# Ranking blocks later and in another order, and the sum for hn moved from GpSimd to VectorE

## The diff under test

Block 4 is ranked third instead of fourth. The ranking of the last six blocks begins at tile 2 instead of tile -9, still 17 tiles for each. The batches of the dense blocks start and spread otherwise. `sparse_by` asks for 45 tenths a tile up to tile 1 (42), 42 for tiles 2 to 21 (33), 32 for 22 to 103 (33, 35 and 43), 43 to 122 and 50 to 127. The sum hn = hi + lo is one VectorE instruction instead of two of GpSimd. The scratch `part` lies elsewhere, and the third ranked block's scores are loaded at tile 4.

```diff
-RANKED = (0, 1, 2, 4, 5, 6, 3, 7)
+RANKED = (0, 1, 4, 2, 5, 6, 3, 7)
...
-RANK_AT, RANK_TILES = -9, 17
-HOT_AT, HOT_TILES = (28, 54, 79, 101), (20, 20, 18, 17)
+RANK_AT, RANK_TILES = 2, 17
+HOT_AT, HOT_TILES = (24, 55, 80, 106), (26, 22, 22, 16)
 SIDE_AT, SIDE_TILES = 26, 74
...
-        tenths += 42 if t < 2 else 33 if t < 30 else 35 if t < 93 else 43 if t < 118 else 39
+        tenths += 45 if t < RANK_AT else 42 if t < 22 else 32 if t < 104 else 43 if t < 123 else 50
...
-    part = [at(f"s6_part{s}", [P, P], F32, F0 + 62 * KB + 512 * s) for s in range(4)]
+    part = [at(f"s6_part{s}", [P, P], F32, R0 + 62 * KB + 512 * s) for s in range(4)]
...
                 for i in range(MADE_PICKS, len(RANKED)):
-                    if n == (UR - QT if i == MADE_PICKS else UR if i == MADE_PICKS + 1 else rank_tile(i - 2, 24) + UR):
-                        if i == MADE_PICKS + 1:
-                            sp.wait_ge(hn_ready, 2)
+                    if n == (UR if i < MADE_PICKS + 2 else rank_tile(i - 2, 24) + UR):
+                        if i == MADE_PICKS:
+                            sp.wait_ge(hn_ready, 1)
...
-            for n in range(2):
-                ks = slice(n * DC // 2, (n + 1) * DC // 2)
-                pool.tensor_tensor(hn[:, ks, :], m.hn_hi[:, 1, ks, :].bitcast(F32), m.hn_lo[:, 1, ks, :].bitcast(F32), ALU.add)\
-                    .then_inc(hn_ready, 1)
             pool.wait_ge(h_turned, SPARSE)
...
-            pe.wait_ge(hn_ready, 2)
+            pe.wait_ge(hn_ready, 1)
...
+            dve.tensor_tensor(hn[:, :, :], m.hn_hi[:, 1, :, :].bitcast(F32), m.hn_lo[:, 1, :, :].bitcast(F32), ALU.add)\
+               .then_inc(hn_ready, 1)
             for t in range(2):
                 dve.tensor_copy(count[:, :, t], m.iota[:, 0:TOPK])
                 dve.tensor_copy(iota2[:, :, t], m.iota[:, :])
             dve.drain()
             for x in range(24, 32):
-                if x == 25:
-                    dve.wait_ge(hn_ready, 1)
                 ranking(0, x)
```

## The program it belongs to

```python
def _peer(h, wq, keys1, keys2, u_tab, v_tab):
    q = (h @ wq).reshape(nb, L, PEER_HEADS, PEER_DKEY)
    s1 = jnp.einsum('blhd,kd->blhk', q[..., :PEER_HALF], keys1)
    s2 = jnp.einsum('blhd,kd->blhk', q[..., PEER_HALF:], keys2)
    v1, i1 = lax.top_k(s1, PEER_TOPK)
    v2, i2 = lax.top_k(s2, PEER_TOPK)
    cand = (v1[..., :, None] + v2[..., None, :]).reshape(nb, L, PEER_HEADS, -1)
    sc, ci = lax.top_k(cand, PEER_TOPK)
    e = (jnp.take_along_axis(i1, ci // PEER_TOPK, axis=-1) * PEER_KEYS
         + jnp.take_along_axis(i2, ci % PEER_TOPK, axis=-1))
    w = jax.nn.softmax(sc, axis=-1)
    ...
        u_sel = u_tab[ex]
        act = jax.nn.gelu(jnp.einsum('td,tjd->tj', hx, u_sel), approximate=False)
        return jnp.einsum('tj,tjd->td', wx * act, v_tab[ex])
```

## Baseline

| what | value |
|---|---|
| time, median of 3 | 3112.34 us (3111.55 to 3122.75) |
| profiled execution | 3111.55 us, span 3109.8 us |
| TensorE busy | 2909.7 us (94%) |
| VectorE busy | 2275.1 us (73%) |
| ScalarE busy | 843.8 us |
| GpSimd busy | 1248.5 us |
| DMA moved | 919.80 MB, mean 296 GB/s |
| granted TensorE clock | 0.960 mean |
| matmuls of the dense first phase (L1591) | 2304 in 144 tiles, 1010.1 us busy, first at 940.1 us |
| products with u rows (L1999) | 512, first at 957.2 us, last at 2095.2 us |

### Profiler output for the unedited kernel

The page is one execution under the profiler, slowest core; times in us unless marked ns, Lnnn a source line. Parts: engine busy times, 40 slices in busy tenths (PEclk is TensorE's granted clock), DMA queues, the critical chain, the costliest instruction groups (busy, mean ns, idle before and its releaser), DMA issues.

```text
span 3109.8 us, 31544 instructions
## 1 busy us (share of the span) xinstructions
PE 2909.7 (94%) x10300; PEld 1573.9 (51%) x10300; DVE 2275.1 (73%) x4446; ACT 843.8 (27%) x1692; POOL 1248.5 (40%) x1103
## 2 busy tenths in 40 slices
PE   7899999889789999899999999997999999999996
PEld 3455777667575544454454454543444444444442
DVE  4798355551677999999989987875676766766777
ACT  3112443321211111366465574850000000000003
POOL 0111111012234444444444444445554555655652
PEclk9999899889899999999999999998999999999998
DMA  4442111023237999999999999999999999999995
GB/s 179 175 158 73 62 29 34 27 82 129 74 108 313 380 409 379 347 382 374 379 382 366 364 373 411 400 416 402 404 403 406 398 405 404 395 405 402 399 402 202
DMA packets 287037, 919.80 MB, mean 296 GB/s; under 512 B 26016, under 2 KB 75424, under 8 KB 279456
## 3 DMA queue, kind: packets, MB, share of 16 engines
q0 software_dynamic: 147456, 536.94, 44.3%
q1 hardware_dynamic: 100784, 301.75, 25.8%
q10 hardware_dynamic: 38640, 79.18, 6.6%
HBM read 830.21 MB, written 87.56 MB: 295 GB/s over the span
## 4 chain that ended last, share of the span: by engine, by line
PE 24%; DMA 22%; DVE 13%; POOL 7%; issue 3%; ACT 1%; another core or an unknown queue 0%; DVEq 0%; ACTq 0%; SPq 0%; POOLq 0%
DMA s_slot<-in_v,s_row 19%; PE s_pu L1591 19%; POOL s_slot L1542 7%; DVE s_slot L1999 6%; PE s_pw L1628 2%; PE s_py L1638 2%; DVE s_hB L2013 2%; DMA s_slot<-in_u,s_row 1%; DMA s_gr<-s_g 1%; DVE s_eq L1908 0%; ACT y L1847 0%; DVE s_eq L1899 0%; DVE s_eq L1904 0%; DVE s_count L2025 0%
## 5 line engine op out<-in xcount | busy, mean ns | idle before, releaser
L1591 PE MATMUL s_pu<-s_hn,s_ut 128*128 128x512 f32 x2304 | 1010.1, 595 | 0.0
L2013 DVE SCALAR_TENSOR_TENSOR s_hB<-s_slot,s_dot,s_hB 128x1024 f32<-128x1024 f32 x469 | 598.3, 1284 | 274.7 <-DMA s_slot<-in_v,s_row 271.4
L1542 POOL DMA_INDIRECT s_slot<-in_v,s_row x512 | 588.2, 1149 | 435.9 <-DVE s_hB L2013 340.2
L1542 POOL DMA_INDIRECT s_slot<-in_u,s_row x512 | 503.6, 984 | 591.3 <-DVE s_slot L1999 508.8
L1591 PEld LDWEIGHTS s_pu<-s_hn,s_ut 128*128 128x128 f32 x2304 | 435.0, 191 | 527.4 <-issue 527.3
L1999 DVE SCALAR_TENSOR_TENSOR s_slot<-s_slot,s_ph 128x1024 f32<-128x1024 f32 x512 | 607.9, 1220 | 74.9 <-DMA s_slot<-in_u,s_row 49.2
L1767 ACT ACTIVATE s_hotw<-s_hot,s_rest 128x128 bf16<-128x128 bf16 x1024 | 308.5, 423 | 27.0 <-ACT s_gst L1714 21.9
L1672 PE MATMUL s_pw<-s_ct,s_vt 128*128 128x512 f32 x512 | 247.4, 606 | 42.4 <-DMA s_vt<-in_v_tiles 42.4
L1824 ACT ACTIVATE s_sq<-y 128x512 f32<-128x512 f32 x16 | 8.9, 628 | 938.0 <-DVE y L2062 937.9
L311 PE MATMUL s_ps<-hn_hi,w_hi 128*128 128x512 f32 x576 | 237.8, 413 | 20.8 <-POOL w_lo L299 11.8
L1672 PE MATMUL s_pu<-s_ct,s_vt 128*128 128x512 f32 x512 | 243.4, 598 | 0.0
(11 more groups left out here) (293 smaller groups left out, 3153.2 us busy)
## 6 DMA issues: line engine op xcount, KB each, us to landing
s_ut<-in_u_tiles SPq DMA_DIRECT2D x128, 512.0 KB
s_vt<-in_v_tiles SPq DMA_DIRECT2D x32, 2048.0 KB, 13.4
s_g<-s_gst ACTq DMA_DIRECT2D x128, 256.0 KB
s_w<-s_wb ACTq DMA_DIRECT2D x16, 2048.0 KB
s_gr<-s_g SPq DMA_DIRECT2D x64, 512.0 KB, 27.6
s_wr<-s_w SPq DMA_DIRECT2D x16, 2048.0 KB, 29.4
s_ada<-in_ada SPq DMA_DIRECT2D x48, 512.0 KB, 5.7
s_ada<-in_ada SPq DMA_DIRECT2D x4, 2048.0 KB, 24.8
```

The costliest lines, as they stand in the source:

```text
L1542: pool.indirect_dma_start(out=slot[s][:, :], out_offset=None, in_=io[kind], in_offset=bass.IndirectOffsetOnAxis(ap=row[b][:, j:j + 1], axi ...
L1591: mm = pe.matmul(pu[:, n % 2, :], ut[n % UR][:, k, :], hn[:, k, :], start=(k == 0), stop=(k == DC - 1))
L2013: dve.scalar_tensor_tensor(y, s, dot[b][:, j:j + 1], y, ALU.mult, ALU.add).then_inc(taken, 1)
```

## Forecast, written ahead of the run

Stage six sets the end: TensorE paces its first phase, the gathers' traffic its second. VectorE +4 us, traffic +10 us and earlier gathers -4 us were summed to about +8 us: 3119 us, range 3095 to 3142.

## Timing with the edit

New time over old: 1.0068, so slower.

The changed kernel took 3137.38 us (median of 6, 3133.89 to 3140.13) against 3113.53 us of the kernel before measured with it (median of 6): the ratio is 1.0068, 95% interval 1.0054 to 1.0083, so it is slower by 21 us (0.68% of 3113.5). The medians alone differ by 24 us; this text goes by the ratio. The profiled executions have spans of 3132.8 us and 3109.8 us.

A forecast was written before the change was run, and what follows sets the result against it.

The forecast's parts named there:

- +4 us of VectorE: VectorE up to tile 24: products +30, later ranking -26, hn sum +4.5, casts -4, earlier batches +4 us.
- +10 us of traffic: Up to tile 24: 23 more gathers, 12 MB or 30 us on full DMA, of which +10 us was taken.
- -4 us for gathers that start earlier: Stage six: the gathers start earlier, taking 4 us off the sum.
- 23 products more are due by tile 24: First phase: the schedule gives 174 products instead of 151 by tile 24, +30 us of VectorE work.
- a later side row: First side row, around 1260 us: part of the extra gathers' traffic delays it, taken as +10 us.
- The lateness comes partly from traffic: Up to tile 24: 23 more gathers need 30 us at 396 GB/s where DMA is full; +10 us taken.
- Nothing comes back: From tile 22 on: fewer products a tile, but TensorE's own work is unchanged, so no time is regained.
- 534 instead of 535: Products before the second phase: nearly the same number, so that phase was said to stay as it was.
- The sum for hn on VectorE: The sum moves to VectorE, an estimated 4.5 us, while two casts beside GpSimd shrink, -4 us.
- The later ranking outweighed by the products: VectorE up to tile 24: ranking 11 tiles later gives -26 us, 23 more products +30 us.
- The prediction's other side: Lighter ranking lets VectorE reach tile 24 on time, the 10.7 us stall goes, 3094 us; faster had chance 0.23.

The follow-up runs named there:

- half gathers: Changed kernel with the first 174 gathers bringing 256 KB instead of 512 KB, products still taking 1024 elements, into scratch: 3152.31 us, ratio 1.0103.

## Looking back

### Why the prediction was right in direction and range, and short in size

The prediction's sum leant to slower, 3119 us with a range to 3142 us, and gave no clear change the largest chance; the time is 3137.38 us, in the range's last 5 us, and 21 us slower by the ratio where 7 were forecast. The cause of the loss is the new table of due products: the changed kernel with the old table took 3110.94 us, a ratio of 0.9972 to the kernel before, while the changed kernel's is 1.0068; the kernel before with nothing but the new table took 3162.25 us, 1.0134.

- **The sum itself.** Its terms, +4 us of VectorE, +10 us of traffic and -4 us for gathers that start earlier, add up to 10 us and not to the 8 us stated. It takes DMA as 0.98 to 1.01 busy beside the full TensorE, but in 940 to 1072 us it was 0.94. The last term came as forecast: the first gather was issued 20.2 us after the start of stage six instead of 24.5 us.
- **The place near tile 26 where TensorE waits for others' work comes 10 us later, because 23 products more are due by tile 24: near in size, at another wait.** TensorE waited 20.2 us there where it had waited 10.7 us. But the forecast was a later side row, held by DMA. The measured wait is for the first batch of one-hots, which the change had moved four tiles forward: VectorE made them late, and a ScalarE pass of 4.8 us follows them. That the size fits so well is in part luck.
- **The lateness comes partly from traffic: right.** With the first 174 products over half of their columns, some 90 us less for VectorE, the wait at tile 26 was still 12.2 us, and VectorE stood 89.8 us for rows up to 1290 us, against 34.3 us in the changed kernel.
- **What it missed early: the other in-order wait.** ScalarE waits for product 128, the last with a u row of block 0, among the activations that empty TensorE's banks. It stood 12.77 us there and 7.35 us for a ranking, and tile 16 came 12.6 us late. The kernel before had 5.81 and 3.65 us at the same two places without holding TensorE. By tile 28 the lateness is 20.3 us instead of 10. VectorE also stood 5.4 us for the scores of the third ranked block, whose ranking begins at tile 2 and whose scores are loaded at tile 4; the kernel before has no such wait. No run loads them sooner, so what this costs isn't shown.
- **"Nothing comes back" from tile 22 on: about 6 us did.** 20.3 us at tile 28 became 14.1 us at tile 127.
- **"534 instead of 535" products, "so that phase stays": the step that failed.** The sum is the same, but its place is not: 107 products fall due in the last 24 tiles instead of 100, and TensorE finds VectorE at product 523 at tile 127 instead of 528. DMA is full there (1.04 of its time), so what is left comes at 1.7 to 2 us a product. From tile 127 to the end the changed kernel took 989.6 us and the kernel before 983.0 us, 6.6 us more. The prediction had itself said that the gathers' traffic paces this phase; it counted what is due by tile 127, not what is done. With 12 of these products pulled into tiles 89 to 103, where DMA had room (0.86 in 1900 to 1950 us), and nothing else changed, the same stretch took 979.3 us, and the kernel was 13 us faster by the ratios (1.0025 against 1.0068). The gain is traffic moved ahead, not an earlier start: VectorE waited 11.03 us for the weights before the first product with g, and TensorE stood 23.5 us between the phases against 24.1 us.
- **The sum for hn on VectorE: right.** The row below is of the changed kernel's VectorE: 4.43 us for the sum, and the cast that had taken 4.55 us takes 0.17 us.

```profile
928.57 4.43 DVE L2020 TENSOR_TENSOR s_hn<-hn_hi,hn_lo 128x4096 f32<-128x4096 f32 x1 [0.83 <-PEq L2133]
932.92 0.17 DVE L2023 CAST s_count<-iota 128x16 bf16<-128x16 f32 x1
```

- **The later ranking outweighed by the products: right in sign.** Without the new table, the later ranking, the moved batches and the sum on VectorE together make the kernel 0.28% faster than before; with it they only soften a loss of 1.34% to 0.68%. The prediction's other side, in which VectorE is on time and the stall goes, came about with the old table: TensorE's longest wait at the batches was 4.2 us, yet this gave 9 us and not 18.

The table costs the changed kernel 0.96%, 30 us by the ratios. The profiled executions with the new and with the old table differ by 21 us: from tile -16 to tile 28 the new table took 22.5 us more (354.3 against 331.8 us), from there to tile 127 8.3 us less, and from tile 127 to the end 6.7 us more (989.6 against 982.9 us). So the early stalls are the larger part and the late backlog the smaller; the remaining 9 us are not placed. The 13 us gained by pulling products forward are more than the backlog costs, because that table is ahead of the old one too (439 products due by tile 103 against 435).

No run took the early stalls away with all else unchanged, so which of the in-order waits costs how much is argued from the traces. Half the work in the early products shortened them, and what was gained was not lost again: tiles 28 to 127 and tile 127 to the end took 837.0 and 989.9 us, in the changed kernel 837.0 and 989.6 us. With the first batches and side rows four tiles later there was still a wait of 17.8 us, at a ratio of 1.0044 (1.0025 to 1.0064), since VectorE was 96% busy and made up nothing in four tiles. With half gathers the time rose to 3152.31 us: TensorE's first tiles were 32 us slower, for a cause that stays open, and VectorE stood 47.2 us for scores. So the share of traffic in the early stall rests on the run with half products alone.

### What to carry to other kernels

Where a static schedule hands work to an engine tile by tile, the sum by the end of a phase isn't enough: compare the due count with what the traffic can bring at the start and in the last tiles. Where traffic paces what follows, each product still open when the leading engine is done is paid for, here with some 1.7 us. Then look for every place where another engine waits in program order for that work; moving one such join later helps only if the late engine gains on the tiles in between. Work that is pulled forward belongs in stretches where both the engine and DMA have room.

### What the runs showed of the hardware

- Two VectorE casts of 128x16 elements took 4.55 and 4.50 us beside two GpSimd sums of 4.5 us each, and 0.17 us once GpSimd had none; a cast of 128x128 between the two GpSimd instructions took 0.23 us. The Trainium skill, in "SBUF — State Buffer", section "🔬 SBUF: two separate sides", calls the port pair that the two engines share "an exclusive lock, not a bandwidth split"; the trace agrees, as each slow cast lasts as long as the GpSimd instruction beside it.
- TensorE stood for 20.2 us up to 1283.47 us. Its granted clock was 0.50 of full speed, 1.2 GHz, in 1283 to 1286 us, and 1.00, 2.4 GHz, in 1289 to 1296 us. The 24 small matmuls behind the stall took 2.72 us, against 1.54 us for the next 24.
- DMA moved 415 GB/s in 2000 to 2100 us of the changed kernel, and at most 417 GB/s in the 50 us stretches from 1000 to 3050 us of all runs. The Trainium skill gives 435 GB/s as the ceiling of the 16 ports, in "DMA: Bandwidth & Descriptors", section "Where 436 GB/s comes from"; the trace agrees, as these stretches stay 4% below it.
- Tiles -16 to 0 took 123.3 us in the kernel before, in the changed one and in the kernel before with the new table, but 131 to 134 us in four of the runs with late ranking. Two of these four have the same program as the changed kernel in these tiles, so it is a difference between executions and not one that their edits made. Its cause isn't known. Later tiles make up a part of it: the changed kernel took 231.0 us from tile 0 to 28, and the run with 12 products pulled forward, with the same program up to there, 223.7 us.
